# Attention products of a hybrid decoder layer, ordered by how many rows they use

### What is the reference?

```python
def sink_attention(q, k, v, mask, sinks):
    s = jnp.einsum('...tkgd,...skd->...kgts', q, k, preferred_element_type=jnp.float32) * (HEAD_DIM ** -0.5)
    s = jnp.where(mask, s, NEG_INF)
    sink = jnp.broadcast_to(sinks.astype(jnp.float32).reshape(N_KV_HEADS, GROUP, 1, 1), s.shape[:-1] + (1,))
    p = jax.nn.softmax(jnp.concatenate([s, sink], axis=-1), axis=-1)[..., :-1]
    return jnp.einsum('...kgts,...skd->...tkgd', p.astype(v.dtype), v)

def swa_prompt(q, k, v, sinks):
    ...
    kk = band_keys(k)
    vv = band_keys(v)
    ...
    o = sink_attention(qb, kk, vv, mask[None, :, None, None], sinks)

def swa_sample(q, k, v, meta_k, meta_v, win_k, win_v, sinks):
    ...
    return o.reshape(B, T, ATTN_WIDTH), (band_k[:, -WINDOW:], band_v[:, -WINDOW:])
```

### What does the change do?

Only the order of matmuls inside two functions of TensorE's program changes, and with it two flags. In `attend` the four heads' products with the own block come first, then the four with the previous block, then the four with the meta rows. So all four sums of the bank are open at once, and only the first matmul in the bank carries `start` and only the last carries `stop`. In `sample_attend` both halves' products with the new tokens come first, then all window products (sequence by sequence, both halves alternating), then all meta products; in the denominators both halves' 128-row products stand ahead of both halves' small ones. The number of instructions, their operands, the waits and the signals stay.

```diff
@@ -573,12 +573,13 @@
                 if k == 0:
                     pe.wait_ge(*G["eMm" if st == 0 else "eM"].at(st, j, 1))
                 ks = slice(32 * k, 32 * k + 32)
-                for c2 in range(2):
-                    for h2 in range(2):
-                        o = pb[b][:, (2 * c2 + h2) * 65:(2 * c2 + h2) * 65 + 65]
-                        pe.matmul(o, lhsT=e[:, h2, c2 * 128:c2 * 128 + 128], rhs=v_st[:, j + 1, k, :], start=True, stop=False)
-                        pe.matmul(o, lhsT=e[:, h2, 256 + c2 * 128:384 + c2 * 128], rhs=v_st[:, j, k, :], start=False, stop=False)
-                        ins = pe.matmul(o, lhsT=em[ks, h2, c2 * 128:c2 * 128 + 128], rhs=vm[ks, c2, :], start=False, stop=True)
+                heads = [(c2, h2, pb[b][:, (2 * c2 + h2) * 65:(2 * c2 + h2) * 65 + 65]) for c2 in range(2) for h2 in range(2)]
+                for c2, h2, o in heads:
+                    pe.matmul(o, lhsT=e[:, h2, c2 * 128:c2 * 128 + 128], rhs=v_st[:, j + 1, k, :], start=(c2 == 0 and h2 == 0), stop=False)
+                for c2, h2, o in heads:
+                    pe.matmul(o, lhsT=e[:, h2, 256 + c2 * 128:384 + c2 * 128], rhs=v_st[:, j, k, :], start=False, stop=False)
+                for c2, h2, o in heads:
+                    ins = pe.matmul(o, lhsT=em[ks, h2, c2 * 128:c2 * 128 + 128], rhs=vm[ks, c2, :], start=False, stop=(c2 == 1 and h2 == 1))
                 ins.then_inc(*G["mm_av"].up(st, j, k))
 
             def hg_scores(st, m):
@@ -674,15 +675,20 @@
                 for h2 in range(2):
                     ps, cs = slice(h2 * 64, (h2 + 1) * 64), slice(h2 * 256, (h2 + 1) * 256)
                     pe.matmul(pb[bo][ps, 0:256], lhsT=vn[:, k * 64:(k + 1) * 64], rhs=by_query(new[:, cs]), start=True, stop=False)
-                    for a in range(16):
-                        pe.matmul(pb[bo][ps, a * 16:(a + 1) * 16], lhsT=vwc[k % 2][:, a, :], rhs=win[:, h2 * 256 + a * 16:h2 * 256 + (a + 1) * 16],
-                                  start=False, stop=False)
-                        pe.matmul(pb[bo][ps, a * 16:(a + 1) * 16], lhsT=vmc[k % 2][:, a, :],
-                                  rhs=met[0:16, h2 * 256 + a * 16:h2 * 256 + (a + 1) * 16], start=False, stop=(a == 15))
+                halves = [(slice(h2 * 64, (h2 + 1) * 64), h2 * 256) for h2 in range(2)]
+                for a in range(16):
+                    for ps, c in halves:
+                        pe.matmul(pb[bo][ps, a * 16:(a + 1) * 16], lhsT=vwc[k % 2][:, a, :], rhs=win[:, c + a * 16:c + (a + 1) * 16], start=False, stop=False)
+                for a in range(16):
+                    for ps, c in halves:
+                        pe.matmul(pb[bo][ps, a * 16:(a + 1) * 16], lhsT=vmc[k % 2][:, a, :], rhs=met[0:16, c + a * 16:c + (a + 1) * 16],
+                                  start=False, stop=(a == 15))
                 for h2 in range(2):
                     ps, cs = slice(h2 * 64, (h2 + 1) * 64), slice(h2 * 256, (h2 + 1) * 256)
                     pe.matmul(pb[bd][ps, 0:256], lhsT=ones_bf[:, :], rhs=by_query(new[:, cs]), start=True, stop=False)
                     pe.matmul(pb[bd][ps, 0:256], lhsT=ones_bf[:, :], rhs=win[:, cs], start=False, stop=False)
+                for h2 in range(2):
+                    ps, cs = slice(h2 * 64, (h2 + 1) * 64), slice(h2 * 256, (h2 + 1) * 256)
                     pe.matmul(pb[bd][ps, 0:256], lhsT=ones_bf[0:16, :], rhs=met[0:16, cs], start=False, stop=False)
                     ins = pe.matmul(pb[bd][ps, 0:256], lhsT=ones_bf[0:1, :], rhs=sinkx[0:1, 4 * k + 2 * h2:4 * k + 2 * h2 + 2].unsqueeze(1).unsqueeze(3).broadcast_to([1, 16, 2, 8]), start=False, stop=True)
                 ins.then_inc(*G["mm_sden"].up(k))
```

### Where does the old version spend its time?

The page is one execution under the profiler, slowest core; times in us unless marked ns, Lnnn a source line. Parts: engine busy times, 40 slices in busy tenths (PEclk is TensorE's granted clock), DMA queues, the critical chain, the costliest instruction groups (busy, mean ns, idle before and its releaser), DMA issues.

```text
span 1797.9 us, 27414 instructions; the slowest of 8 cores (1782.5 to 1797.9 us)
## 1 busy us (share of the span) xinstructions
PE 1434.3 (80%) x8636; PEld 711.6 (40%) x8636; DVE 963.7 (54%) x1941; ACT 747.8 (42%) x1334; POOL 197.8 (11%) x255
## 2 busy tenths in 40 slices
PE   4556983467897799997886999889779998875994
PEld 3233653223443355443443444344334443432442
DVE  1342146554355468655565475656547666564744
ACT  2343122244463366433643554355245444633530
POOL 1120100011111000121110001212000021210001
PEclk9788575698899999998989999999999998996997
DMA  9899639989952433784232343373324442331342
GB/s 175 187 224 213 135 89 263 186 211 164 164 118 100 152 126 124 180 210 123 95 120 107 129 162 141 104 207 106 140 100 164 145 149 82 111 125 59 141 152 83
DMA packets 65437, 259.21 MB, mean 144 GB/s; under 512 B 8226, under 2 KB 29858, under 8 KB 41586
## 3 DMA queue, kind: packets, MB, share of 16 engines
q1 hardware_dynamic: 52482, 211.36, 34.2%
q0 software_dynamic: 12816, 46.11, 17.9%
HBM read 258.57 MB, written 60.45 MB: 177 GB/s over the span
## 4 chain that ended last, share of the span: by engine, by line
PE 64%; DMA 10%; DVE 10%; ACT 7%; issue 7%; POOL 1%; DVEq 0%; ACTq 0%; SPq 0%; POOLq 0%
PE pb L535 28%; PE pb L542 19%; PE pb L852 5%; DMA sb_wbuf<-W 2%; PE pb L579 2%; DMA ss_xmT<-xmT 2%; PE pb L581 2%; DVE sb_stat L1112 2%; DVE sp_gt L1164 1%; PE pb L552 1%; DMA ss_kTc<-s 1%; DMA metakv<-sb_kv 1%; DMA Wb<-sb_wbuf 1%; DMA sb_xe<-xstok 1%; PE pb L680 1%
## 5 line engine op out<-in xcount | busy, mean ns | idle before, releaser
L535 PE MATMUL pb<-sp_ke,sb_wbuf 128*128 128x512 bf16 x1408 | 313.6, 381 | 4.5 <-ACT sp_ke L1057 4.5
L535 PEld LDWEIGHTS pb<-sp_ke,sb_wbuf 128*128 128x128 bf16 x1408 | 136.2, 98 | 161.7 <-issue 7.8
L542 PE MATMUL pb<-sb_wbuf,sb_xTb 128*128 128x512 bf16 x576 | 149.7, 411 | 8.2 <-ACT sb_v_st L940 4.6
L542 PE MATMUL pb<-sb_wbuf,sp_xTb 128*128 128x512 bf16 x576 | 147.8, 407 | 5.2 <-DMA sb_wbuf<-Wb 5.2
L960 ACT ACTIVATE sb_tg<-pb 128x512 f32<-128x512 f32 x108 | 64.1, 593 | 173.1 <-PE pb L542 172.6
L535 PE MATMUL pb<-sb_xTb,sb_wbuf 128*128 128x512 bf16 x448 | 106.4, 399 | 16.7 <-DMA sb_xTb<-xT 10.6
L1202 DVE TENSOR_TENSOR sb_xe<-sb_xe,sb_masks 128x512 bf16<-128x512 bf16 x136 | 59.4, 454 | 102.3 <-ACT sb_xe L989 99.7
L1074 ACT ACTIVATE sp_rg<-pb 128x512 f32<-128x512 f32 x88 | 52.6, 598 | 128.2 <-PE pb L535 128.2
L535 PE MATMUL pb<-sp_xTb,sb_wbuf 128*128 128x512 bf16 x448 | 101.9, 387 | 0.0
L852 PE MATMUL pb<-sb_wbuf,sb_xe 128*128 128x512 bf16 x448 | 98.3, 379 | 0.0
L542 PE MATMUL pb<-sb_wbuf,sp_kb 128*128 128x512 bf16 x256 | 75.3, 448 | 22.8 <-ACT sp_kb L1037 22.8
(11 more groups left out here) (261 smaller groups left out, 2443.8 us busy)
## 6 DMA issues: line engine op xcount, KB each, us to landing
sb_wbuf<-Wb SPq DMA_DIRECT2D x134, 1024.0 KB, 5.6
sb_wbuf<-W POOLq DMA_DIRECT2D x24, 1024.0 KB, 13.9
Wb<-sb_wbuf SPq DMA_DIRECT2D x24, 1024.0 KB, 11.6
Wb<-W POOLq DMA_DIRECT2D x11, 1024.0 KB, 13.0
sb_xe<-xtok SPq DMA_DIRECT2D x34, 256.0 KB, 5.7
y<-sp_x SPq DMA_DIRECT2D x16, 512.0 KB, 3.0
ss_s0f<-s SPq DMA_DIRECT2D x8, 512.0 KB, 5.2
ss_kTc<-s SPq DMA_DIRECT2D x8, 512.0 KB, 5.2
```

The lines of the kernel that those rows point to most:

```text
L535: ins = pe.matmul(pb[b][:, 0:n], lhsT=w[:, k, c4 * 128:(c4 + 1) * 128], rhs=rhs(k), start=(k == 0), stop=(k == 7))
L542: ins = pe.matmul(pb[b][0:m, :], lhsT=lhs(k), rhs=w[:, k, :], start=(k == 0), stop=(k == 7))
```

### What were the times without the change?

| what | value |
|---|---|
| median of 3 runs | 1798.86 us (1798.74 to 1804.01) |
| the profiled execution | 1798.94 us; its span on the slowest core is 1797.9 us |
| spans of the eight cores | 1782.5 to 1797.9 us |
| mean granted TensorE clock of the cores | 0.888 to 0.892 |
| busy: TensorE, VectorE, ScalarE, POOL | 80%, 54%, 42%, 11% |
| busy of the 16 DMA engines by slices | 90% or more in most of the first seven slices of 45 us, mostly 20 to 40% after slice 15 |

### What did the forecast say?

TensorE was taken to bound the kernel. Savings of 36.6 us in attend and 31.8 us in sample_attend, 68.4 us in all, off the profiled 1798.9 us gave 1730 us, with a range of 1711 to 1753.

### Did it help?

The edit saved 3.6% of the run time.

| | before | after |
|---|---|---|
| median of the runs, on one chip | 1801.43 us (1798.74 to 1805.65) | 1737.14 us (1734.37 to 1739.29) |
| ratio of the two, with its 95% interval | | 0.9639 (0.9624 to 0.9653) |
| the profiled execution | 1798.94 us | 1737.56 us |
| spans of the eight cores, and their mean | 1782.5 to 1797.9 us, 1791.3 | 1716.7 to 1736.5 us, 1725.6 |

The kernel became 3.6% faster; forecast were 1730 us, and 1711 to 1753 as the range. Another core is the slowest one now (core 3; it was core 1), so stretches are compared on core 1 of both, or as means over the eight cores.

A forecast was written before the change was run, and what follows sets the result against it.

The forecast's parts named there:

- The step s of 0.035: In attend, each of ten steps between matmuls of one row count takes 0.035 us, bounds 0.027 to 0.04.
- A sample call of 4.3 us: sample_attend: 0.25 + 1.73 + 0.30 + 1.98 = 4.3 us in place of 12.25, saving 7.95 a call.
- the bound of 9.0: sample_attend: upper bound of 9.0 us saved a call, with half the 0.027 step and the denominators' halves side by side.
- The sample stretch loses 32 us on the path: Four sample_attend calls in stage 0 save 31.8 us in all, and the state loop behind starts 32 us earlier.
- Loads cost nothing: Sample stretch: cache and weight loads, landing in 11.5 us, stay covered by 3.5, 20 and 5 us, so cost nothing.
- rival 3: Sample stretch: loads come late, squeezed DMA work sets its length and all 32 us are lost: 1762 us; chance 6%.
- Six attends absorbed: Mixers of stages 2 to 4: two attends each save nothing, waiting for VectorE's mask; 62 of 68 count, 36.6 us.
- rival 2: Mixers: ScalarE becomes the bound, half of the 64 attends are absorbed, 15 us are lost: 1745 us; chance 13%.
- rival 1: Mixers: denser work keeps the clock up in dense groups, 16 us more gained: 1714 us; chance 12%.
- Merge, up and down shift earlier as a whole: Merge, up and down hold no attend and only shift earlier as a whole.
- Rival 4: attend and sample_attend: matmuls with new weights on the same rows stay 0.13 and 0.15 us apart: 1781 us; chance 4%.
- Rival 5: attend and sample_attend: with sums open side by side, moving to another bank region costs a full matmul: 1897 us; chance 3%.

The follow-up runs named there:

- Experiment 3: Kernel before, old order and flags, but attend's meta products take all 128 rows in place of 32, so outputs aren't the reference's: ratio 0.978, median 1769.63 us.
- experiment 2: Kernel before with only the new start and stop flags in attend, order head by head as before: ratio 0.9994.
- experiments 4 and 5: 4: kernel before with attend in two groups of two heads, 0.9926; 5: changed kernel with one change of rows less per call, 0.9603 to the kernel before.

### Why was the prediction right, and where it was not?

**TensorE bounds the kernel, and the gap goes with the change of rows: right.** Experiment 3 takes away the change of rows alone and all gaps go; experiment 2 the flags alone, and nothing does.

**The step s of 0.035 and an attend of 0.61 us: right**, 0.57 measured, saved 0.63 against 0.59, within the bounds of 0.54 and 0.67. The step is 0.033.

**A sample call of 4.3 us: too long.** It is 3.25 without the stall, a gain of 9.0. That meets the bound of 9.0 by luck: half the step with the denominators' halves side by side, as I described it, makes 9.7 (0.86 and 0.84 more than 8.0), and the step wasn't halved. The failed term is the denominators, 1.14 us and not 1.98. Their rows of before had both halves one after the other, and from these I priced each matmul alone, although the change puts them in pairs and the earlier trace rows show such pairs overlapping. The window and meta products, with the two changes, took 1.92 against 1.73 + 0.30.

**The sample stretch loses 32 us on the path: right in sum, by two errors that cancel.** 4 x 9.0 + 4 x 0.63 = 38.5 us were taken out; the stretch gave 33.4, against 34.2 forecast for these calls together. Of the difference of 5.1, 4.0 is the stall at "issue", which no step of mine had, and 0.3 the loads.

**Loads cost nothing: nearly right.** On core 1 a weight lands in 14.6 us in the stretch in place of the 11.5 that I took, and the cache's keys in 7.9 and values in 9.9; on core 0 these take 18.4, 10.2 and 14.8. The cover of 3.5 us for the third call was about used up: on core 0 there is

```profile
PE pb L648 <- DMA sb_xTb<-cwv: 2.1, 2, 1.1
```

and as a mean over the cores 0.3 us. The forecast had 41 us of DMA work in 46 us and called it close; the share was 0.94, and what that cost was not the loads of rival 3 but the supply of instructions.

**Six attends absorbed: too few, and made good by the clock.** The view of TensorE's waits in the mixers of stage 2, core 1, before:

```profile
PE pb L579 <- DVE sb_xe L1202: 6.6, 1, 6.6
PE pb L552 <- ACT sb_eM L980: 6.5, 4, 2.4
...
PE pb L766 <- ACT sb_xe L989: 0.9, 1, 0.9
PE pb L620 <- DVE sb_ATs L1221: 0.8, 1, 0.8
```

and after:

```profile
PE pb L552 <- ACT sb_eM L986: 6.5, 4, 2.4
PE pb L578 <- DVE sb_xe L1208: 5.9, 3, 4.9
PE pb L772 <- ACT sb_xe L995: 2.1, 3, 1.0
PE pb L621 <- DVE sb_ATs L1227: 2.0, 1, 2.0
```

The wait at the masked matmul went from 0.8 to 2.0, as the forecast of 1.9 has it:

```profile
823.85 0.22 PE L621 MATMUL pb<-sp_hv,sb_ATs 128*128 128x128 bf16 x1 [2.05 <-DVE sb_ATs L1227]
```

But it isn't the only one. As means over the cores and sums over the four mixers, TensorE's waits grew from 59.5 to 71.5 us: at this mask by 2.7 (2.4 to 5.1; I had 3.5), for VectorE's masks of the weights (`eTm`) by 3.8 (13.0 to 16.8), for ScalarE ahead of L772 by 4.0 (3.6 to 7.6; transposes of keys, four a stage, three of them right behind an attend), and for a DMA of weights in stage 3 by 1.5. In all 12.0 us, or 19 attends in place of 6, of which rival 2 has the 4.0 for ScalarE; 64 x 0.63 = 40.3 less 12.0 is 28.3.

That the mixers still gave 33.9 is rival 1, in part. The view by windows for the dense groups of core 1, stage 2, which stood at 843.00 and 893.60 before:

```profile
843.00:846.30 3.30, 3.30 (x9) 1.02 (x8) 2.41 (x5) 0.04 (x1) 0.00 (x0) 0.52 0.36 139
...
893.60:896.30 2.70, 2.70 (x9) 1.01 (x9) 1.07 (x4) 0.07 (x1) 0.00 (x0) 0.64 0.00 0
```

and groups of the same stage after, the second and the last being those two:

```profile
767.00:770.30 3.30, 3.30 (x13) 1.14 (x12) 2.38 (x4) 0.60 (x1) 1.02 (x2) 0.57 0.00 0
...
789.90:791.70 1.80, 1.80 (x11) 0.70 (x8) 1.27 (x3) 0.66 (x2) 0.48 (x1) 1.00 0.00 0
...
826.40:829.00 2.60, 2.60 (x13) 0.96 (x12) 2.15 (x8) 2.04 (x4) 0.74 (x2) 0.72 0.79 262
836.70:838.50 1.80, 1.80 (x13) 0.86 (x11) 1.39 (x4) 0.65 (x2) 0.43 (x1) 1.00 0.00 0
```

Two groups that ran at a mean clock of 0.52 and 0.64 run at 1.00. Two others moved the other way: the group at 826.40 has 0.72, and the one of before at the same place (883.50 to 885.40) had 1.00, and ahead of it stands the wait of 2.05 us that has grown; the first group of the stage, at 767.00, has 0.57 and had 1.00 before (818.30 to 820.20). Over all cores and stages, dense groups of eight longer than 2.2 us went from 12.0 to 8.0 a core, and the mean of a group from 2.105 to 2.031 us; with 84 groups that is 6.2 us back, against the 16 of rival 1. 40.3 - 12.0 + 6.2 = 34.5, and 33.9 were measured (34.2 forecast). So here too the sum stood on two terms that were off in opposite directions: 12 absorbed and not 3.5, and 6 back and not 0. That they cancel is luck.

**From the sum to the time.** 33.4 + 33.9 = 67.3 us of the 68.4 came. The rest of the kernel took 1.6 us more, so the mean span fell by 65.7. "Merge, up and down shift earlier as a whole" missed here: the merges took 4.2 us more at their lower clock (0.871 in place of 0.890), two thirds of what the clock gave back in the mixers, and the stretches ahead of the sample calls and behind them took 3.0 less. The slowest core lies 10.9 us above the mean after (1736.5 against 1725.6) and lay 6.6 above it before: that is 4.3 more, with the cores' spread and not a step of mine. 1.1 + 1.6 + 4.3 are the 7 us between 1730 and the measured 1737.

**The rule.** Rival 4 fell: the four meta products of a call, each with new weights on the same 32 rows, take 0.23 us with the change that follows (159.53 to 159.76), not 3 x 0.13 and that change. The Trainium skill, "TensorE: Matmul & The Clock Gate", section "Part 3: Packing small matmuls", lets a weight load overlap only where its row group differs; these rows don't agree, and the measurement decides. The other rule, the drain at a change of the tiling mode that the Trainium skill, "TensorEngine Tiling (Array Packing)", section "Key Properties", states, agrees with the traces: experiment 3 has no changes and no gaps, and in experiments 4 and 5 the length of an attend goes by the number of changes.

Rival 5 fell with experiments 2 and 3, at a mean step of 0.048 us (0.57 / 12).

### What carries over to other kernels?

Order small matmuls by the number of rows that their weights use, and count the changes of rows, not the matmuls: a step with one takes 0.11 to 0.13 us here, as much as three or four products with 65 columns, so that a product with 128 rows in place of 32 can be the cheaper one (0.37 us an attend against 0.57), where the rows that don't belong can be held at zero. Put matmuls that write different halves of the partitions next to each other. Before you book time taken off a dense engine, list every wait of that engine in the stretch, as part of the time saved turns into a longer wait at each of them. Look at whether many short instructions now meet busy DMA engines, and at the clock in stretches that you didn't touch.

### What did the runs show of the hardware that was not expected?

- TensorE can run out of instructions: 2.5 to 3.7 us idle at "issue" in the middle of 32 like matmuls, where 32 matmuls pass in 1.0 us and the DMA share is 0.94. It ends 1.25 to 1.56 us behind the end of a packet of 16384 bytes of an instruction queue, and with a DMA share of 0.50 it is gone.
- Two matmuls with 256 columns into different halves of the partitions take 0.21 us together, as long as one; with 16 columns a step is 0.03 in alternation and 0.05 without. All of these are at the lower clock.
- The clock shifts in stretches on both sides of a change: on core 1 in stage 2 two dense groups go from a mean clock of 0.52 and 0.64 to 1.00, and two from 1.00 to 0.72 and 0.57. The merges, whose work and waits stay, run at 0.871 in place of 0.890 and take 4.2 us more.
- Open sums cost nothing: with four open in one bank the ratio is 0.9994 (0.9968 to 1.0019).
